# In steps 0 to 5 of each of four attentions, the unit of another product is issued before the turning of the probabilities instead of behind it

## The chip, the cores and the metric

The kernel runs on one core of a Trainium2 chip. Its time is in device microseconds (us), for one launch with all inputs in HBM. The engines are named as the profile names them: PE (TensorE, the matmuls), PEld (its weight loads), ACT (ScalarE), DVE (VectorE), POOL (GpSimd), SP (SyncE, which only issues DMAs here). Each engine takes its instructions in the order in which the program gives them and waits, where told to, for a semaphore to reach a count.

## The reference, cut to what matters

Two blocks of a small transformer run one after the other on x (256 tokens of width 1024): two layers with DeepNorm and a convolving feed-forward, then an attention layer and a gated linear recurrence. There are four attentions of 8 heads each, here called MLA, MoBA, SWA and FGT. All four have the same core; they differ in what is added to the scores. Cut to that core:

```
s = einsum('bhqd,bhkd->bhqk', q, k) * scale + (mask | alibi | relative bias | decay)
p = masked_softmax(s)                 # causal; SWA: a window of 128, with a sink
o = einsum('bhqk,bhkd->bhqd', p, v)
y = merge_heads(o) @ w_o              # SWA and FGT: their heads joined, times silu(gate), @ w_out
```

In block one, x = layer_norm(alpha * x + mod * y) follows, and modulation vectors come from c_act @ mod_w, a large matrix read once.

## The kernel before, in words

Every engine's program is written out by hand, in order; no scheduler moves anything. Weights stream from HBM in chunks, and a chunk is used in two halves, called units. For each unit ACT writes a rounded copy (`w_hi`, line 1058) and DVE the rest (`w_lo`, line 1572); a ring of six units lies between them and PE. A product is done as three matmuls, high by high, high by low and low by high (lines 529 to 531 and 535 to 537), so a unit is 12 or 24 matmuls.

An attention runs as a pipeline over heads in steps t = 0 to 9 (lines 659 to 690). In step t PE issues

- the scores of head t+1 (lines 652 and 655), into one of two banks of PSUM; for that it waits until DVE is through with head t-1 (`shifted`);
- the turning (transposes) of the probabilities of head t-1 into bank 2 (line 671), behind a wait for `prob_ready`, which ACT gives, and for the copy of the turn before (`probT_ready`);
- the product of head t-2 with its values into bank 3 (lines 685 and 687), behind a wait for that head's copy, and for bank 3 to be read: `o_ready` of the head before in MLA and MoBA, `pair_read` at every second head in SWA and FGT;
- `beside(t)`: one unit of some other product, so that PE is not idle while the softmax goes on.

ACT's step t (lines 1183 to 1230) is, in this order: the copy of the turned head t-1 (line 1195); the two exponentials of head t+1 (lines 1202 and 1204); `w_hi` of a unit five ahead; the attention's own side work (copies out of PSUM); the copy of the output of head t-2 (line 1216, or 1221 for a pair); the scaling of the probabilities of head t+1 (lines 1228 and 1230). DVE's step t (lines 1808 to 1848) is: add mask or bias and take the row maxima of head t+1 (lines 1821 and 1823), `shifted` (line 1832), `w_lo` of a unit, the reciprocals (line 1842), in MLA and MoBA the low part `o_lo` of the output of head t-2 (line 1846), and then what the attention gives it besides, mostly one or two steps of the modulation sum (lines 1599 and 1602).

What `beside` is:

- MLA: t = 0 and 1 two units of the key and value product (with a small swap in t = 1, line 848); t = 2 nothing; t = 3 `fold(1)`, which adds up the modulation (lines 596 and 601) into banks 4 to 7; t = 4 to 8 one unit each of the output projection, in t = 4 behind a wait until DVE has read all of the fold (`fold_summed`).
- MoBA: t = 0 to 5 the six units of input chunks 9 to 11; t = 6 to 9 units of the output projection, in t = 6 behind a wait until ACT has copied chunk 11 (`turn_read` 12). The scores of head 6, in step 5, wait until it has copied chunk 10 (`turn_read` 11); ACT does that in its step 4 (line 1368).
- SWA: t = 0 to 9 units of five chunks of the FGT inputs.
- FGT: t = 0 to 5 six units of the gates; t = 6 `fold(9)`; t = 7 and 8 units of the output projection.

Of the kernel before, what the change touches and what calls it, by code (L numbers as in the profile page):

```python
# [203 lines left out]
def build(nc, w, consts, out):  # L204
# [29 lines left out]
    with ExitStack() as ctx:  # L234
# [5 lines left out]
        def sem(name):  # L240
            if name not in sems:
                sems[name] = ctx.enter_context(nc.semaphore(name))
            return sems[name]
# [47 lines left out]
        def head_cols(t, n):  # L291
            return t[:, n * CAUSAL:(n + 1) * CAUSAL]
# [227 lines left out]
        def _(pe):  # L520
# [124 lines left out]
            def score(kind, scores, h):  # L645
                g = HEAD[kind] + h
                if h >= 2:
                    pe.wait_ge(sem("shifted"), g - 1)
                b = bank[h % 2]
                ops = scores(h)  # L650
                for i, (q, k) in enumerate(ops):
                    pe.matmul(b[:, 0:P], q[:, 0:P], k[:, 0:P], start=i == 0, stop=i == len(ops) - 1,
                              skip_group_check=True)
                for i, (q, k) in enumerate(ops):
                    ins = pe.matmul(b[:, P:CAUSAL], q[:, P:S], k[:, 0:S], start=False, stop=i == len(ops) - 1,  # L655
                                    skip_group_check=True)
                ins.then_inc(sem("scores"), 1)

            def attention(kind, scores, value, pair, beside):

                h0 = HEAD[kind]
                for t in range(HEADS + 2):
                    if t + 1 < HEADS:
                        score(kind, scores, t + 1)
                    if 1 <= t <= HEADS:
                        g = h0 + t - 1
                        pe.wait_ge(sem("prob_ready"), g + 1)
                        if t >= 2:
                            pe.wait_ge(sem("probT_ready"), g)
                        for i in range(3):  # L670
                            ins = pe.transpose(bank[2][:, i * P:(i + 1) * P],
                                               prob[:, (g % SD) * CAUSAL + i * P:(g % SD) * CAUSAL + (i + 1) * P],
                                               ident)
                        ins.then_inc(sem("prob_turned"), 1)
                    if t >= 2:
                        h = t - 2
                        g = h0 + h
                        pe.wait_ge(sem("probT_ready"), g + 1)
                        if pair and h >= 2 and h % 2 == 0:
                            pe.wait_ge(sem("pair_read"), outs0[kind] + h // 2)  # L680
                        if not pair and h:
                            pe.wait_ge(sem("o_ready"), g)
                        dst = bank[3][:, 0:S]
                        pt = head_cols(probT, g % 2)
                        pe.matmul(dst, value(h, 0), pt[:, 0:S], start=not (pair and h % 2), stop=False,  # L685
                                  skip_group_check=True)
                        ins = pe.matmul(dst[:, P:S], value(h, 1), pt[:, S:CAUSAL], start=False, stop=True,
                                        skip_group_check=True)
                        ins.then_inc(sem("head_out"), 1)
                    beside(t)  # L690

            outs0 = {"mla": 0, "moba": 8, "swa": 0, "fgt": 4}

# [216 lines left out]

            score("mla", mla_scores, 0)
            attention("mla", mla_scores, mla_value, False, mla_beside)
            out_projection("mla_o", 2)
            norm_turns(0)
# [32 lines left out]
            def moba_value(h, t):  # L947
                if h == 6 and t == 0:
                    pe.wait_ge(sem("turn_read"), 12)
                return vtile(t, h)  # L950

            attention("moba", moba_ready, moba_value, False, moba_beside)
            out_projection("moba_o", 6, (0, 1))
            norm_turns(2)
# [25 lines left out]

            score("swa", swa_scores, 0)
            attention("swa", swa_scores, lambda h, t: vtile(t, h // 4 * 2 + h % 2), True, swa_beside)
            turn_chunk(("b_v", 1))
            turn_chunk(("a_gate", 0))
# [1288 lines left out]
```

## Time and profile before

| | us |
|---|---|
| time, median of 3 runs (lowest, highest) | 955.88 (954.54, 957.18) |
| the profiled execution, its own time | 952.38 |
| its span, first to last instruction | 950.6 |
| PE busy | 845.1 (89%) |
| DVE busy | 739.1 (78%) |
| ACT busy | 525.3 (55%) |

The chain that ended last runs 61% of the span through PE, 20% through DVE and 10% through ACT. In the trace MLA's steps lie from about 95 to 149 us, MoBA's from 420 to 472, SWA's from 726 to 772 and FGT's from 785 to 832. In a row of the timeline the first number is the start, the second how long it took to the last of the merged instructions, and what stands in brackets is how long the engine was idle before it, with the instruction that released it.

### The profile page before, as it was taken

How to read it: one execution, taken by the hardware profiler on the slowest of the kernel's cores; microseconds unless marked ns; L12 is line 12 of the kernel's file. 1: busy time of each engine (PE TensorE's matmuls, PEld its weight loads, DVE VectorE, ACT ScalarE, POOL GpSimd, SP SyncE). 2: the span in 40 equal slices, each digit the busy share in tenths (PEclk: the TensorE clock that was granted, in tenths of full speed). 3: DMA queues.
4: the chain of work that ended last, by engine and by line, in shares of the span. 5: the costliest groups of instructions: out<-in, count | busy, mean ns of one | idle time of the engine just before them, and what ended most of it. 6: DMA issues, size and time to landing. Idle time of an engine off the chain costs nothing.

```text
span 950.6 us, 14975 instructions
## 1 busy us (share of the span) xinstructions
PE 845.1 (89%) x5749; PEld 777.3 (82%) x5749; DVE 739.1 (78%) x1153; ACT 525.3 (55%) x899; POOL 81.0 (9%) x118
## 2 busy tenths in 40 slices
PE   0487699999999999998899999999878999998886
PEld 0377577999999988988689999999768999888874
DVE  3879777888788778777787888677678856688886
ACT  0355655654544547447474435444473867666783
POOL 1000110002000000013000021110000000000120
PEclk9998999999999999999999999999999999999999
DMA  8966646677978764993847689987534775437331
GB/s 327 303 216 242 252 155 200 199 266 255 344 264 325 273 222 152 385 368 120 295 166 282 231 262 293 267 259 245 179 110 135 256 261 171 139 127 244 134 133 44
DMA packets 122678, 216.31 MB, mean 228 GB/s; under 512 B 12235, under 2 KB 97975, under 8 KB 115440
## 3 DMA queue, kind: packets, MB, share of 16 engines
q1 hardware_dynamic: 106828, 134.79, 42.6%
q0 software_dynamic: 12960, 72.46, 22.1%
q10 hardware_dynamic: 2820, 8.11, 2.7%
q8 instruction: 46, 0.75, 0.3%
q14 instruction: 24, 0.20, 0.1%
HBM read 214.18 MB, written 1.15 MB: 227 GB/s over the span
## 4 chain that ended last, share of the span: by engine, by line
PE 61%; DVE 20%; ACT 10%; issue 5%; DMA 3%; SPq 0%; DVEq 0%; ACTq 0%
PE bank L529 11%; PE bank L531 11%; PE bank L530 11%; PE bank L535 7%; PE bank L537 7%; PE bank L536 7%; DVE w_lo L1572 4%; DVE modsum L1602 3%; DMA raw<-in_mod_w 2%; ACT w_hi L1058 2%; ACT kk L1125 1%; PE bank L655 1%; PE bank L601 1%; PE bank L685 1%; DVE kk L2165 1%
## 5 line engine op out<-in xcount | busy, mean ns | idle before, releaser
L529 PE MATMUL bank<-h_hi,w_hi 128*128 128x256 f32 (+2 forms) x1184 | 342.1, 289 | 21.4 <-DVE h_lo L1725 9.2
L1572 DVE TENSOR_TENSOR w_lo<-raw,w_hi 128x1024 fp32r<-128x1024 f32 (+2 forms) x250 | 291.8, 1204 | 65.4 <-ACT w_hi L1058 65.0
L530 PE MATMUL bank<-h_lo,w_hi 128*128 128x256 f32 (+2 forms) x1184 | 337.7, 285 | 0.0
L531 PE MATMUL bank<-h_hi,w_lo 128*128 128x256 f32 (+2 forms) x1184 | 337.5, 285 | 0.0
L1058 ACT ACTIVATE w_hi<-raw 128x1024 fp32r<-128x1024 f32 (+2 forms) x250 | 249.7, 1028 | 88.9 <-PE bank L531 28.3
L529 PEld LDWEIGHTS bank<-h_hi,w_hi 128*128 128x128 f32 (+2 forms) x1184 | 228.6, 193 | 27.6 <-issue 21.5
L530 PEld LDWEIGHTS bank<-h_lo,w_hi 128*128 128x128 f32 (+2 forms) x1184 | 228.9, 193 | 1.4 <-issue 0.5
L531 PEld LDWEIGHTS bank<-h_hi,w_lo 128*128 128x128 f32 (+2 forms) x1184 | 228.6, 193 | 0.2
L535 PE MATMUL bank<-w_hi,o_hi 128*128 128x512 f32 x312 | 125.5, 402 | 6.1 <-ACT vv L1368 4.6
L537 PE MATMUL bank<-w_hi,o_lo 128*128 128x512 f32 x312 | 122.2, 392 | 0.0
L536 PE MATMUL bank<-w_lo,o_hi 128*128 128x512 f32 x312 | 122.2, 392 | 0.0
L1602 DVE SCALAR_TENSOR_TENSOR modsum<-modraw,small,modsum 128x2048 f32<-128x2048 f32 (+1 forms) x45 | 90.7, 2015 | 6.0 <-DMA modraw<-in_mod_w 2.7
L535 PEld LDWEIGHTS bank<-w_hi,o_hi 128*128 128x128 f32 x312 | 59.1, 189 | 19.7 <-ACT vv L1368 4.8
L537 PEld LDWEIGHTS bank<-w_hi,o_lo 128*128 128x128 f32 x312 | 58.8, 189 | 12.8
L536 PEld LDWEIGHTS bank<-w_lo,o_hi 128*128 128x128 f32 x312 | 59.1, 189 | 11.5 <-issue 0.5
L471 POOL DMA_DIRECT2D modraw<-in_mod_w x52 | 28.0, 538 | 385.9 <-DVE modsum L1602 134.6
L1249 ACT ACTIVATE kk<-kk 128x512 f32<-128x512 f32 x22 | 13.9, 632 | 67.1 <-DVE kk L1873 67.1
L471 POOL DMA_DIRECT2D modraw<-in_ada_w x32 | 17.5, 547 | 383.9 <-DVE modsum L1602 200.4
L1602 DVE SCALAR_TENSOR_TENSOR of<-modraw,small,of 128x2048 f32<-128x2048 f32 (+1 forms) x21 | 41.9, 1994 | 3.9 <-DMA modraw<-in_mod_w 1.4
L1255 ACT ACTIVATE o_hi<-kk 128x512 fp32r<-128x512 f32 x22 | 13.9, 632 | 45.8 <-DVE kk L1877 45.8
L1244 ACT ACTIVATE kk<-bank,cols 128x256 f32<-128x256 f32 x44 | 22.4, 560 | 28.8 <-PE bank L531 28.7
L1202 ACT ACTIVATE prob<-prob,stat 128x128 f32<-128x128 f32 x32 | 12.8, 401 | 31.6 <-DVE stat L1832 21.4
(274 smaller groups left out, 1157.4 us busy)
## 6 DMA issues: line engine op xcount, KB each, us to landing
raw<-in_ffn_w_in SPq DMA_DIRECT2D x88, 512.0 KB, 6.0
modraw<-in_mod_w POOLq DMA_DIRECT2D x36, 1024.0 KB, 6.4
raw<-in_ffn_w_out SPq DMA_DIRECT2D x44, 512.0 KB, 7.4
modraw<-in_ada_w POOLq DMA_DIRECT2D x16, 1024.0 KB, 5.3
raw<-in_attn_w_in SPq DMA_DIRECT2D x26, 512.0 KB, 5.4
raw<-in_moba_w_in SPq DMA_DIRECT2D x24, 512.0 KB, 8.6
modraw<-in_mod_w POOLq DMA_DIRECT2D x16, 512.0 KB, 4.3
modraw<-in_ada_w POOLq DMA_DIRECT2D x16, 512.0 KB, 4.6
```

What stands on the lines that cost most here:

```text
L471: pool.dma_start(modraw[:, slot, at:at + src.shape[1]], src).then_inc(sem(f"mod_in{slot}"), 16)
L529: pe.matmul(dst, cut(hi(u)), a_hi, start=first, stop=False, skip_group_check=True)
L530: pe.matmul(dst, cut(hi(u)), a_lo, start=False, stop=False, skip_group_check=True)
L531: return pe.matmul(dst, cut(lo(u)), a_hi, start=False, stop=last, skip_group_check=True)
L535: pe.matmul(dst, a_hi, cut(hi(u)), start=first, stop=False, skip_group_check=True)
L536: pe.matmul(dst, a_hi, cut(lo(u)), start=False, stop=False, skip_group_check=True)
L537: return pe.matmul(dst, a_lo, cut(hi(u)), start=False, stop=last, skip_group_check=True)
L1058: act.activation(hi(v), raw_unit(v), ACT.Copy).then_inc(sem("w_hi_ready"), 1)
L1244: act.activation(tiles(conv, s, s + 1), bank[0][:, t * S:(t + 1) * S], ACT.Identity, bias=cb[:, f:f + 1], scale=w2[:, 2 * FT + f:2 * FT + ...
L1249: act.activation(tiles(gated, s, s + 2), tiles(conv, s, s + 2), ACT.Gelu_apprx_tanh).then_inc(sem("ff_gelu"), 1)
L1572: dve.tensor_tensor(lo(v), raw_unit(v), hi(v).bitcast(F32), ALU.subtract).then_inc(sem("w_lo_ready"), 1)
L1602: ins = dve.scalar_tensor_tensor(acc, src, ck, acc, ALU.mult, ALU.add)
```

## The change

In `attention` of PE's program, `beside(t)` is called right behind the scores for t below 6 and at the step's end from 6 on. Nothing else differs; ACT's, DVE's, POOL's and SP's instructions stand as before.

```
                     if t + 1 < HEADS:
                         score(kind, scores, t + 1)
+                    if t < 6:
+                        beside(t)
                     if 1 <= t <= HEADS:
                         g = h0 + t - 1
                         pe.wait_ge(sem("prob_ready"), g + 1)
...
                         ins.then_inc(sem("head_out"), 1)
-                    beside(t)
+                    if t >= 6:
+                        beside(t)
```

First place, PE in MLA, from the end of `fold(1)` (step 3) to the first matmul of step 4's unit. L652 and L655 are scores, L671 (after: L673) the turn, L685 and L687 (after: L687 and L689) the product with the values, L601 the fold, L535 the unit. Before:

```order
L601 MATMUL bank<-cst,modsum 128x128 x3
L652 MATMUL bank<-kk,qz 128x128 [waits shifted]
L652 MATMUL bank<-of 128x128
L655 MATMUL bank<-kk,qz 128x256
L655 MATMUL bank<-of 128x256
L671 MATMUL bank<-cst,prob 128x128 [waits probT_ready,prob_ready]
L671 MATMUL bank<-cst,prob 128x128 x2
L685 MATMUL bank<-probT,vv 128x256 [waits o_ready,probT_ready]
L687 MATMUL bank<-probT,vv 128x128
```

And after:

```order
L601 MATMUL bank<-cst,modsum 128x128 x3
L673 MATMUL bank<-cst,prob 128x128 [waits probT_ready,prob_ready]
L673 MATMUL bank<-cst,prob 128x128 x2
L687 MATMUL bank<-probT,vv 128x256 [waits o_ready,probT_ready]
L689 MATMUL bank<-probT,vv 128x128
L652 MATMUL bank<-kk,qz 128x128 [waits shifted]
L652 MATMUL bank<-of 128x128
L655 MATMUL bank<-kk,qz 128x256
L655 MATMUL bank<-of 128x256
L535 MATMUL bank<-w_hi,o_hi 128x512 [waits w_lo_ready,o_ready,w_hi_ready,fold_summed]
```

The turn of head 2 and the product of head 1 went from ahead of the fold to behind it, and only step 4's scores now stand between them and the unit that waits for `fold_summed`.

Second place, PE in MoBA around step 6, where the order goes back. Before, the end of step 5's unit, then step 6 up to its unit:

```order
L537 MATMUL bank<-w_hi,h_lo 128x256
L652 MATMUL bank<-kk,qz 128x128 [waits shifted]
L655 MATMUL bank<-kk,qz 128x256
L671 MATMUL bank<-cst,prob 128x128 [waits probT_ready,prob_ready]
L671 MATMUL bank<-cst,prob 128x128 x2
L685 MATMUL bank<-probT,vv 128x256 [waits o_ready,probT_ready]
L687 MATMUL bank<-probT,vv 128x128
L535 MATMUL bank<-w_hi,o_hi 128x512 [waits w_lo_ready,o_ready,w_hi_ready,turn_read]
```

And after:

```order
L537 MATMUL bank<-w_hi,h_lo 128x256
L673 MATMUL bank<-cst,prob 128x128 [waits probT_ready,prob_ready]
L673 MATMUL bank<-cst,prob 128x128 x2
L687 MATMUL bank<-probT,vv 128x256 [waits o_ready,probT_ready]
L689 MATMUL bank<-probT,vv 128x128
L652 MATMUL bank<-kk,qz 128x128 [waits shifted]
L655 MATMUL bank<-kk,qz 128x256
L673 MATMUL bank<-cst,prob 128x128 [waits probT_ready,prob_ready]
L673 MATMUL bank<-cst,prob 128x128 x2
L687 MATMUL bank<-probT,vv 128x256 [waits o_ready,probT_ready]
L689 MATMUL bank<-probT,vv 128x128
L535 MATMUL bank<-w_hi,o_hi 128x512 [waits w_lo_ready,o_ready,w_hi_ready,turn_read]
```

The turn of head 4 and the product of head 3 moved behind step 5's unit, so two turns and two products follow each other with only the scores of head 7 between them.

## Rows read from the trace of the kernel before

**Rows 1.** The page's first part: busy time, share, instructions of PE.

```profile
PE 845.1 (89%) x5749; PEld 777.3 (82%) x5749; DVE 739.1 (78%) x1153; ACT 525.3 (55%) x899; POOL 81.0 (9%) x118
```

**Rows 2.** Waits of PE, whole span: total us, times, longest.

```profile
PE bank L652 <- ACT kk L1321: 5.3, 1, 5.3
...
PE bank L685 <- DVE o_lo L1846: 3.3, 3, 1.5
PE bank L671 <- ACT prob L1230: 3.2, 3, 1.7
```

**Rows 3.** Timeline of MLA, steps 3 to 5 (start us, us, what, [idle before]).

```profile
119.61 0.49 ACT L1195 ACTIVATE probT<-bank 128x384 f32<-128x384 f32 x1 [1.79 <-PE bank L671]
...
121.31 0.42 DVE L1846 TENSOR_TENSOR o_lo<-bank,o_hi 128x256 fp32r<-128x256 f32 x1
...
122.24 0.69 DVE L1617 TENSOR_TENSOR grow<-bank,grow 128x512 f32<-128x512 f32 x1 [0.51 <-PE bank L596]
...
123.71 1.28 DVE L1620 TENSOR_REDUCE modc<-bank 128x4 f32<-128x512 f32 x2
123.77 0.39 PE L652 MATMUL bank<-kk,qz 128*128 128x128 f32 x2
...
125.08 0.49 PE L671 MATMUL bank<-cst,prob 128*128 128x128 f32 x3
...
125.61 0.49 ACT L1195 ACTIVATE probT<-bank 128x384 f32<-128x384 f32 x1 [3.61 <-PE bank L671]
...
125.98 0.47 PE L535 MATMUL bank<-w_hi,o_hi 128*128 128x512 f32 x1
...
128.84 0.38 PE L652 MATMUL bank<-kk,qz 128*128 128x128 f32 x2
```

**Rows 4.** Timeline of MLA, ends of steps 5 and 7.

```profile
132.91 1.04 ACT L1058 ACTIVATE w_hi<-raw 128x1024 fp32r<-128x1024 f32 x1
...
134.25 0.42 DVE L1846 TENSOR_TENSOR o_lo<-bank,o_hi 128x256 fp32r<-128x256 f32 x1 [1.05 <-ACT o_hi L1216]
...
140.89 0.67 PE L685 MATMUL bank<-probT,vv 128*128 128x256 f32 x2 [1.48 <-DVE o_lo L1846]
```

**Rows 5.** Timeline of MoBA, steps 5 and 6.

```profile
444.01 0.57 ACT L1368 ACTIVATE kk<-bank 128x512 f32<-128x512 f32 x1
...
444.72 0.46 PE L652 MATMUL bank<-kk,qz 128*128 128x128 f32 x2 [0.71 <-ACT kk L1368]
...
445.98 0.49 ACT L1195 ACTIVATE probT<-bank 128x384 f32<-128x384 f32 x1 [0.44 <-PE bank L671]
...
448.45 0.40 ACT L1202 ACTIVATE prob<-prob,stat 128x128 f32<-128x128 f32 x1 [1.98 <-DVE stat L1832]
...
449.31 0.39 PE L652 MATMUL bank<-kk,qz 128*128 128x128 f32 x2
...
456.71 0.79 PE L535 MATMUL bank<-w_hi,o_hi 128*128 128x512 f32 x1 [4.57 <-ACT vv L1368]
...
460.91 0.49 PE L671 MATMUL bank<-cst,prob 128*128 128x128 f32 x3
```

**Rows 6.** Timeline of SWA, copy and product in step 6.

```profile
756.38 0.36 ACT L1221 ACTIVATE of<-bank 128x256 f32<-128x256 f32 x1
...
757.37 0.60 PE L685 MATMUL bank<-probT,vv 128*128 128x256 f32 x2
```

**Rows 7.** Timeline of FGT, steps 5 and 6.

```profile
811.00 0.49 ACT L1195 ACTIVATE probT<-bank 128x384 f32<-128x384 f32 x1 [1.50 <-PE bank L671]
...
813.95 0.49 ACT L1230 ACTIVATE prob<-prob,stat 128x256 f32<-128x256 f32 x1
...
814.33 0.39 PE L652 MATMUL bank<-kk,qz 128*128 128x128 f32 x2
...
816.16 0.49 ACT L1195 ACTIVATE probT<-bank 128x384 f32<-128x384 f32 x1 [1.72 <-PE bank L671]
```

**Rows 8.** Window in MoBA: us, busy PE, PEld, DVE, ACT, POOL, clock, DMA, GB/s.

```profile
456.20:459.60 3.40, 2.89 (x7) 2.31 (x8) 2.64 (x3) 1.42 (x4) 0.00 (x0) 0.50 0.59 247
```

More of the change, by code:

```diff
@@ L664, in attention @@
                         score(kind, scores, t + 1)
+                    if t < 6:
+                        beside(t)
                     if 1 <= t <= HEADS:
@@ L689, in attention @@
                         ins.then_inc(sem("head_out"), 1)
-                    beside(t)
+                    if t >= 6:
+                        beside(t)
             outs0 = {"mla": 0, "moba": 8, "swa": 0, "fgt": 4}
```

## The prediction

> **What bounds the kernel now.** I read the page's first part, then the waits of PE, then the timeline of each attention on PE, ACT and DVE together, then the granted clock in windows. The first part says that PE works for 89% of the span [rows 1], so what counts is whether PE waits more or less, and the attentions are the only places that the change touches. In the waits, the reader is to see how little there is to win: PE waited 3.2 us in all for probabilities to turn, and 3.3 us for `o_lo`, which frees bank 3; the largest single wait in an attention, 5.3 us in MLA before the scores of head 4, is for a copy by ACT and stands ahead of `beside` in both orders [rows 2]. In the timeline the reader is to see who waits otherwise: ACT. It was idle 1.79 and 3.61 us in MLA, and 1.50 and 1.72 us in FGT, for PE's turn [rows 3, 7], since each ACT step begins with the copy of the turned head. A turn that comes later delays the whole ACT step behind it: exponentials, `w_hi`, side copies, output copy, scaling.
>
> **The change part by part.** Nothing is added or removed; PE issues the same matmuls. Taken as a ring, a step was scores, turn, product, unit, and is now scores, unit, turn, product. So against the turns the scores come one unit earlier, which gives the softmax more time, and against the scores the turn comes one unit later. The wait for probabilities gets more cover. Three things pay for it: what hangs on the copy of the turned head, the fold in MLA, and step 6, where the order goes back and no unit stands between two turns. No DMA moves on its queue: SP waits for `w_lo` and POOL for the modulation sum, both on DVE, and ACT's and DVE's orders are unchanged.
>
> Durations, from MLA: scores 1.31 (123.77 to 125.08), turn and product 0.90 (to 125.98), unit 2.86 (to 128.84); ACT's copy starts 0.53 behind the turn's start (125.08 to 125.61); from that copy to `o_lo` 1.70 (119.61 to 121.31) [rows 3], and about 1.0 more in a step in which ACT also makes a `w_hi` (1.04) [rows 4].
>
> *MLA, steps 3 and 4.* The 5.3 us wait stays; the fold then runs ahead of the turn of head 2, and as the work is the same, scores 5 start at 123.77 as before. The turn now starts 0.90 ahead of that, at 122.87. Copy 123.40, `o_lo` of head 1 at 125.10, done 125.52. DVE reads the fold only behind it: two additions of 0.69 and a pair of reductions of 1.28 [rows 3], done at 128.2; before, the same reads ended at 124.99 and the unit of step 4, which waits for them, could start at 125.98 at once. Now PE reaches that unit at 125.08 and waits 3.1 us. The unit ends at 131.06, turn and product at 131.96, against 128.84: **+3.1**. Queued behind the waiting unit is the turn of head 3, so ACT gets its next copy late too, and nothing makes up for it.
>
> *MLA, steps 6 and 7.* Step 5 at the durations above ends at 137.03 (its turn starts at 136.13), scores 7 at 138.34, the turn of head 5 at 138.67. The product of head 4 then needs bank 3 read, which had a unit to happen under before. The copy starts at 136.66, `o_lo` of head 3 at 139.4, done 139.8: PE waits 1.1. That `o_lo` stood at 134.25 and is 5.1 later. The wait of 1.48 in front of the product of head 5 [rows 4] hangs on the next round behind it on DVE (two modulation steps, maxima, then ACT and `o_lo`), which starts from there: 140.89 becomes 146.0. From here on PE goes from unit to unit as before. MLA: **+5.1**.
>
> *MoBA.* Through step 4 PE runs up to one unit ahead. Then the scores of head 6 wait for ACT's copy of chunk 10, and that copy's place, 444.01, is set by ACT and DVE, not by PE; so scores 6 start at 444.72 as before [rows 5], and the idle time before them grows from 0.71 by a unit to about 3.8. From 444.72 to scores 7 at 449.31 stands the same work, but the turn of head 4 is at its end: 449.31 - 0.90 = 448.41, its copy at 448.94 instead of 445.98, 2.96 later. ACT had 1.98 idle behind that copy before the exponentials at 448.45, so 1.0 is left over; it passes through the exponentials, `o_lo` of head 3, the next modulation step and the copy of chunk 11 to the unit of step 6, which waited for that copy 4.57 until 456.71 [rows 5]. MoBA: **+1.0**.
>
> *SWA.* PE's lead ends at the product of head 4, which waits for the output copy of a pair. ACT makes that copy at 756.38 (0.36) by its own order, so the product can start at 756.8 rather than 757.37 [rows 6]: **-0.5**. The waits at the first turns that go away earlier are inside that and not counted again.
>
> *FGT.* PE hardly waits here. Step 5's turn moves from the head of its unit to its end, 0.90 ahead of scores 7 at 814.33: 813.43, copy at 813.96 instead of 811.00, 2.96 later. ACT was idle 1.72 before its next copy at 816.16 [rows 7]; 1.2 is left, less about 0.1 by which instructions overlap. It goes by the exponentials and reciprocals of head 7 to DVE's reading of `fold(9)` and so to the units of step 7. FGT: **+1.1**.
>
> *The clock.* Two new idle stretches of PE appear, 3.1 us in MLA and 3.8 in MoBA. Behind the 4.57 us in MoBA the granted clock was 0.50 (of two levels, 1.2 and 2.4 GHz) for 3.4 us [rows 8], and the unit that ran there took from 456.71 to 460.91, 4.20 instead of 2.86 [rows 3, 5]: a price of 1.34. No row shows an idle stretch of just 3.1 or 3.8 us. The bounds are no fall (0) and a fall behind each (2.7). I take one fall, for the stretch in MoBA, the nearer to 4.57: **+1.3**. The Trainium skill ("TensorE: Matmul & The Clock Gate", section "HAM oscillation — how this bites in real kernels") describes bursts of matmuls parted by waits, each of which starts cold again; by that rule both stretches would be paid, and the sum below would be +9.4 and the time 965.3.
>
> The sum is +5.1 + 1.0 - 0.5 + 1.1 + 1.3 = **+8.0 us**. Downstream of each attention PE works without a wait for long, so I carry it whole. The profiled execution took 952.38 (span 950.6 and 1.8 around it), 3.5 below the median of the three runs; added to that execution it gives 960.4, added to the median 955.88 it gives 963.9.
>
> **The rivals.**
> *Faster.* PE keeps its lead: the waits for probabilities (3.2) and the one third of the `o_lo` waits that lies in a unit's reach (1.0) go, and nothing replaces them: -4.2, 951.7. For it: these are the waits that the new order covers. The place that decides is step 4's unit in MLA: if the fold is read by the time PE gets there (125.1 in the old trace's time), the loss falls away. Against it: `o_lo` of head 1 and the turn ahead of it stand before the fold in DVE's and PE's orders.
> *No change.* PE waits 3.1 in MLA, but ACT and DVE have enough idle time behind it to catch up, so that the 1.48 already there absorbs about half, step 6 is free, and MoBA's and FGT's 1.0 vanish in ACT's idle time: +1.6 - 0.5, 957.0. For it: ACT is busy 55% of the span. Against it: ACT waits in the same step for PE's turn, and slack is counted above.
> *Slower still.* The clock falls behind both new stretches and stays low for two such stretches each time, four prices of 1.34 instead of one: +6.7 + 5.4 = +12.1, 968.0. For it: a fall has been seen in MoBA itself. Against it: 3.1 us is well below 4.57.
> That the change does nothing is excluded by the order of the matmuls.
>
> **How the numbers follow.** Forecast 0.68, slower still 0.15, no change 0.12, faster 0.05. A measurement of this kernel tells 0.3%, 2.9 us, from no change: 953.0 to 958.8. Slower by more holds the forecast, the slower rival and a little of the third: 0.85; the same 0.10; faster 0.05. The range begins under the forecast without a clock fall and with MLA's +3.1 alone (955.9 + 3.1 - 0.5 + 1.0 = 959.5), into the no-change case, at 957.5, and ends past the slower rival, at 968.5.
>
> **What would show it.** Right: in MLA a wait of about 3 us in front of the first matmul of step 4's unit, released by DVE's reductions of the fold; in step 6 a wait of about 1 us for `o_lo`; in MoBA about 3.8 us in front of scores 6, released by ACT's copy; the waits for probabilities in steps 1 to 5 gone; ACT waiting for the turn longer in FGT. Wrong: if PE reaches step 4's unit in MLA with the fold read; if scores 6 in MoBA start early, so that the lead is kept; or if MLA's end, from the span's start, moves by less than 3 us.

## The result: 9.8 us slower, and the profile after

The changed kernel takes 964.99 us (median; 963.59 to 966.77) against 955.21 for the kernel before, 9.8 more. The ratio is 1.0107, with a 95% interval of 1.0090 to 1.0125, so +8.6 to +11.9 us (10.2 by the ratio itself). The forecast was 963.9. The profiled execution took 964.88 (span 963.1).

The first part of the profile's page stands against [rows 1], and the waits of PE (total, times, longest) against [rows 2]:

```profile
PE 853.5 (89%) x5749; PEld 785.1 (82%) x5749; DVE 739.5 (77%) x1153; ACT 524.3 (54%) x899; POOL 80.9 (8%) x118
```

```profile
PE bank L535 <- DVE modc L1623: 2.6, 1, 2.6
PE bank L687 <- DVE o_lo L1849: 2.1, 1, 2.1
```

The second is of MLA alone, its two new waits. PE is busy 8.4 us longer with the same 5749 matmuls: that is no added work, and the mean granted clock of the execution is 0.966 (0.982 before). The waits for turned probabilities (3.2 us) are gone. In their place stands a wait of 2.6 in front of a unit, for DVE's reduction of the fold. Counted from the scores of head 4 to the second fold (L601 with `kk`), MLA took 32.74 us before:

```profile
116.03 0.77 PE L652 MATMUL bank<-kk,qz 128*128 128x128 f32 x2 [5.34 <-ACT kk L1321]
...
148.77 1.04 PE L601 MATMUL bank<-cst,kk 128*128 128x128 f32 x8
```

In the changed kernel it takes 39.09, from 116.83 to 155.92. The timeline of its steps 3 and 4 (start, us, what, [idle before]) shows how it comes about:

```profile
116.83 0.76 PE L652 MATMUL bank<-kk,qz 128*128 128x128 f32 x2 [5.34 <-ACT kk L1324]
...
119.52 3.46 PE L596 MATMUL bank<-modsum,ones 128*128 128x512 f32 x4
...
123.69 0.49 PE L673 MATMUL bank<-cst,prob 128*128 128x128 f32 x3
...
124.22 0.49 ACT L1198 ACTIVATE probT<-bank 128x384 f32<-128x384 f32 x1 [5.60 <-PE bank L673]
...
125.88 0.42 DVE L1849 TENSOR_TENSOR o_lo<-bank,o_hi 128x256 fp32r<-128x256 f32 x1
...
126.22 1.28 DVE L1620 TENSOR_TENSOR grow<-bank,grow 128x512 f32<-128x512 f32 x2
127.42 1.28 DVE L1623 TENSOR_REDUCE modc<-bank 128x4 f32<-128x512 f32 x2
...
128.75 0.50 PE L535 MATMUL bank<-w_hi,o_hi 128*128 128x512 f32 x1 [2.60 <-DVE modc L1623]
...
133.21 0.49 PE L673 MATMUL bank<-cst,prob 128*128 128x128 f32 x3
```

Read it from the bottom: the unit waits for DVE; DVE reads the fold only behind `o_lo`; `o_lo` needs ACT's step, which was idle 5.60 (1.79 in [rows 3]) because the turn now stands behind the fold. And the unit itself takes 4.46 us, from 128.75 to 133.21, instead of 2.86: the clock fell. MLA's steps 6 and 7, against [rows 4], and the second fold:

```profile
141.40 0.42 DVE L1849 TENSOR_TENSOR o_lo<-bank,o_hi 128x256 fp32r<-128x256 f32 x1 [1.05 <-ACT o_hi L1219]
...
141.93 0.67 PE L687 MATMUL bank<-probT,vv 128*128 128x256 f32 x2 [0.88 <-issue]
...
148.04 0.67 PE L687 MATMUL bank<-probT,vv 128*128 128x256 f32 x2 [2.11 <-DVE o_lo L1849]
...
155.92 1.04 PE L601 MATMUL bank<-cst,kk 128*128 128x128 f32 x8
```

The profile puts the 0.88 down to nothing that it sees ("issue"), but `o_lo`, for which that product waits, ended at 141.82, just ahead of it.

In MoBA the scores of head 6 start where ACT's copy lets them, 30.98 us behind the first scores in both kernels, but after an idle stretch of 3.48 instead of 0.71 [rows 5]:

```profile
451.88 0.76 PE L652 MATMUL bank<-kk,qz 128*128 128x128 f32 x2 [3.48 <-ACT kk L1371]
...
457.89 0.49 PE L673 MATMUL bank<-cst,prob 128*128 128x128 f32 x3
458.42 0.49 ACT L1198 ACTIVATE probT<-bank 128x384 f32<-128x384 f32 x1 [5.73 <-PE bank L673]
...
461.60 0.67 PE L687 MATMUL bank<-probT,vv 128*128 128x256 f32 x2 [1.57 <-DVE o_lo L1849]
...
467.05 0.79 PE L535 MATMUL bank<-w_hi,o_hi 128*128 128x512 f32 x1 [4.57 <-ACT vv L1371]
```

The turn follows the scores by 6.01 us. Before it was 0.73, from 444.72 in [rows 5] to

```profile
445.45 0.49 PE L671 MATMUL bank<-cst,prob 128*128 128x128 f32 x3
```

and ACT's idle time before its copy grows from 0.44 to 5.73. In SWA the product of head 4 waits for the pair's copy, as forecast, and in FGT the copy of head 4 comes 30.21 us behind the first scores instead of 27.35, and no longer leaves ACT any idle time before the next one (1.72 in [rows 7]):

```profile
767.41 0.37 ACT L1224 ACTIVATE of<-bank 128x256 f32<-128x256 f32 x1
...
767.92 1.19 PE L687 MATMUL bank<-probT,vv 128*128 128x256 f32 x2 [2.21 <-ACT of L1224]
...
773.04 0.49 PE L673 MATMUL bank<-cst,prob 128*128 128x128 f32 x3
...
826.01 0.49 ACT L1198 ACTIVATE probT<-bank 128x384 f32<-128x384 f32 x1 [1.68 <-PE bank L673]
...
829.17 0.48 ACT L1198 ACTIVATE probT<-bank 128x384 f32<-128x384 f32 x1
```

Windows of the changed kernel (us, busy PE, PEld, DVE, ACT, POOL, granted clock, DMA, GB/s) at the three new idle stretches. Behind each of them PE ran at the lower level, in MLA after a first 0.70 us of the unit at the upper one:

```profile
128.75:129.45 0.70, 0.70 (x3) 0.60 (x4) 0.66 (x2) 0.00 (x0) 0.00 (x0) 1.00 0.00 0
129.40:132.50 3.10, 3.10 (x9) 2.43 (x8) 2.67 (x7) 0.00 (x0) 0.53 (x1) 0.52 0.27 48
451.00:456.80 5.80, 4.92 (x21) 4.77 (x22) 4.53 (x8) 1.69 (x5) 1.71 (x2) 0.50 0.12 18
767.90:770.80 2.90, 2.88 (x11) 2.72 (x12) 2.29 (x7) 2.90 (x10) 0.00 (x0) 0.50 0.98 348
```

### The profile page after: what moved, and what is told of

The parts are those of the page before. It is cut to its first block, busy times and chain, and to the rows that moved or that the text cites. A ratio compares the mean times of both kernels' runs of the same rounds, so it can differ in the third digit from the quotient of the medians.

```text
span 963.1 us, 14975 instructions
## 1 busy us (share of the span) xinstructions
PE 853.5 (89%) x5749; PEld 785.1 (82%) x5749; DVE 739.5 (77%) x1153; ACT 524.3 (54%) x899; POOL 80.9 (8%) x118
## 4 chain that ended last, share of the span: by engine, by line
PE 62%; DVE 20%; ACT 9%; issue 5%; DMA 2%; SPq 0%; DVEq 0%; ACTq 0%
PE bank L529 11%; PE bank L530 11%; PE bank L531 11%; PE bank L535 7%; PE bank L536 7%; PE bank L537 7%; DVE w_lo L1575 4%; DVE modsum L1605 3%; DMA raw<-in_mod_w 2%; ACT w_hi L1061 1%; ACT kk L1128 1%; PE bank L601 1%; ACT prob L1207 1%; DVE kk L2168 1%; PE bank L655 1%
## 5 line engine op out<-in xcount | busy, mean ns | idle before, releaser
L535 PE MATMUL bank<-w_hi,o_hi 128*128 128x512 f32 x312 | 126.4, 405 | 7.9 <-ACT vv L1371 4.6
L535 PEld LDWEIGHTS bank<-w_hi,o_hi 128*128 128x128 f32 x312 | 59.5, 191 | 21.9 <-ACT vv L1371 4.8
L1198 ACT ACTIVATE probT<-bank 128x384 f32<-128x384 f32 x32 | 15.5, 484 | 44.4 <-PE bank L673 44.4
```

What stands on the lines that cost most here:

```text
L535: pe.matmul(dst, a_hi, cut(hi(u)), start=first, stop=False, skip_group_check=True)
L1198: act.activation(head_cols(probT, g % 2), bank[2][:, 0:CAUSAL], ACT.Copy).then_inc(sem("probT_ready"), 1)
```

## The experiments

Stage times below run, in MLA, from the scores of head 4 to the second fold (32.74 before, 39.09 after); in MoBA, from the first scores to step 6's unit (42.97 and 46.15); in FGT, from the first scores to the second half of `fold(9)` (34.90 and 35.56). Times are ratios to the kernel before in the same set of runs, also given in us. A stage's length is that of the one profiled execution: with the old order, MoBA's came out at 42.94 to 42.97 and FGT's at 34.89 or 34.90 in every run, but MLA's at 32.1 to 32.9 over five runs, so MLA's stage is good to about 0.4.

**One attention at a time.** The condition in `attention`, with the unit at the step's end wherever it is false:

```
+                    early = kind == "mla" and t < 6            # e1_mla
+                    early = kind == "moba" and t < 6           # e2_moba
+                    early = kind in ("swa", "fgt") and t < 6   # e3_swa_fgt
```

> The new order in MLA alone, the other three attentions as before. Theory (the loss is the sum of local waits, and most of it is made in MLA): from the scores of head 4 to the second fold of the output, 32.74 us before and 39.09 in the changed kernel, takes 38.5 to 39.5; in front of the first matmul of step 4's unit stands a wait of about 2.6 us for DVE's reduction of the fold, and behind it a stretch at clock 0.50; the time is 5.5 to 7 us above the kernel before. Rival (what MLA loses is taken back by slack before the next wait, and the 9.8 us come from MoBA and from clock falls elsewhere): the stage takes as long but the time is 0 to 3 us above the kernel before.

> The new order in MoBA alone. Theory: scores 6 wait about 3.5 us for ACT's copy of chunk 10, the clock falls behind that wait, and the stage loses about 3 us up to the unit of step 6: the time is 2 to 4 us above the kernel before. Rival (MoBA loses only what ACT's late copy passes on, +1.0, and the clock fall in it is only moved from one place to another): +0 to +1.5 us.

> The new order in SWA and FGT alone. Theory: SWA wins 0.3 to 0.5 us at the product of head 4 but may pay it back by a clock fall behind its wait for the pair copy (2.2 us in the changed kernel); FGT loses 0.7 to 1.1 through the later copy of head 4: together 0 to +1.5 us. Rival (the first turns that no longer wait give more than that, because the clock does not fall in SWA's first steps): -1 to -3 us.

Measured: MLA alone 1.0067 (1.0049 to 1.0085), +6.4; MoBA alone 1.0018 (1.0007 to 1.0030), +1.7; SWA and FGT alone 1.0015 (1.0004 to 1.0026), +1.4. The sum is 9.5, against 9.8 (10.2 by the ratio) for all four: the losses are local and add up. MLA's stage took 38.75, with the same wait in it. MoBA's time came out under the expected range and does not by itself exclude that run's rival; its stage, 45.23, is 2.26 longer than before, with the low clock behind scores 6 as an added fall, which does. That is less than in the changed kernel, since the clock was low there for a shorter time. FGT's was 35.56 again. The rivals of MLA alone and of SWA and FGT alone fall by their times.

**What in MLA costs.** First the fold back behind the turn, the rest as changed; then the fold early, but step 4's unit behind the turn again, in MLA alone:

```
+                    early = t < 6 and (kind, t) != ("mla", 3)  # e4_fold_behind
+                    early = kind == "mla" and t < 4            # e8_mla_4
```

> The changed kernel, but in MLA's step 3 the fold stands behind the turn and the product as before (steps 0 to 2, 4 and 5 keep the new order). Theory (the loss in MLA begins with the fold being read late by DVE): step 4's unit finds the fold read and does not wait, no clock fall there; step 6 still waits about 1 us for o_lo; from the scores of head 4 to the second fold 34.5 to 36 us instead of 39.1, and the time is 3 to 4.5 us below the changed kernel, so 5 to 7 above the kernel before. Rival (what costs is that the turns of steps 4 and 5 come a unit later, whatever the fold does): the wait comes back in steps 6 and 7 as longer waits for o_lo, the stage still takes 38 us or more and the time is within 1.5 us of the changed kernel.

> The new order in MLA's steps 0 to 3 alone: the fold stands ahead of the turn of head 2, but step 4's unit behind the turn of head 3 again. Theory (the fold is read late because DVE reads it behind o_lo of head 1, and PE waits for it wherever the unit stands; the turn of head 3 is just no longer held back): PE waits about 1.8 us before step 4's unit, for DVE's reduction; the waits for o_lo in steps 6 and 7 stay as before the change, and the stage from the scores of head 4 to the second fold takes 34.5 to 36 us (32.7 before, 38.8 to 39.1 with all six steps changed): +2 to +3.5 us. Rival (the late fold alone makes the loss): the stage takes 38 us or more, +5.5 to +7.

With the fold behind the turn: 1.0060 (1.0048 to 1.0072), +5.7, so 4.1 less than the changed kernel's 9.8. Step 4's unit does not wait; what is left are the two waits of steps 6 and 7, here with the second fold (L601):

```profile
136.65 0.67 PE L688 MATMUL bank<-probT,vv 128*128 128x256 f32 x2 [0.87 <-issue]
...
142.76 0.67 PE L688 MATMUL bank<-probT,vv 128*128 128x256 f32 x2 [2.12 <-DVE o_lo L1850]
...
150.63 1.04 PE L601 MATMUL bank<-cst,kk 128*128 128x128 f32 x8
```

The scores of head 4 started at 116.53, so the stage took 34.10, 1.4 over before. With the fold early and step 4's unit behind the turn: 1.0014 (1.0005 to 1.0023), +1.3. The unit still waits, but the turn of head 3 does not wait with it:

```profile
126.85 0.50 PE L535 MATMUL bank<-w_hi,o_hi 128*128 128x512 f32 x1 [1.41 <-DVE modc L1624]
...
142.70 0.67 PE L688 MATMUL bank<-probT,vv 128*128 128x256 f32 x2 [1.73 <-DVE o_lo L1850]
...
150.56 1.04 PE L601 MATMUL bank<-cst,kk 128*128 128x128 f32 x8
```

From 115.56 that is 35.00, +2.3. So of MLA's 6.35 the late fold by itself is 2.3, and the early units of steps 4 and 5 by themselves 1.4. Each is good to about 0.4 (see above). The remaining 2.65, a fall of the clock among them, come only where the two meet: a unit that waits, with the turn behind it. The wait was shorter than expected (1.41, not 1.8), and the time below the expected range; stage and time differ by 1.0, which the interval (+0.5 to +2.2) nearly covers.

**What the clock costs.** The changed kernel, with 24 transposes of a constant, which nothing reads, in front of both new waits; they write bank 2 once its last turn is copied:

```
+            def idle(count, copied=0):
+                if copied:
+                    pe.wait_ge(sem("probT_ready"), copied)
+                for _ in range(count):
+                    pe.transpose(bank[2][:, 0:P], ident, ident)
...
                 if t == 4:
+                    idle(24, HEAD["mla"] + 3)
                     pe.wait_ge(sem("fold_summed"), fold_n[0])
...
                 if h == 6:
+                    idle(24, HEAD["moba"] + 4)
                     pe.wait_ge(sem("turn_read"), 11)
```

> The changed kernel, with 24 transposes of a constant into bank 2 (nothing reads them) in front of the two new waits: step 4's unit in MLA and the scores of head 6 in MoBA. They take about 0.11 us each, so PE is busy through most of the 2.6 and 3.5 us and both waits end as before. Theory (the waits themselves cost about 3 us in MLA and nothing in MoBA; the falls of the clock behind them cost 1.6 and 1.5 to 2.4 on top): the clock stays at 1.00 behind both, step 4's unit takes 2.9 us instead of 4.5, the stretch from scores 6 to scores 7 in MoBA 4.6 instead of 7.0, and the time is 2.5 to 4 us below the changed kernel. Rival (the clock falls come anyway, at another place, since the number of falls in a run is set elsewhere): within 1 us of the changed kernel.

Measured: 1.0070 (1.0054 to 1.0086), +6.7, so 3.1 less than the changed kernel's 9.8, the two from different sets of runs and each good to about 1.6. The timeline (L650 the transposes, L680 the turns):

```profile
125.97 2.78 PE L650 MATMUL bank<-cst 128*128 128x128 f32 x24
...
131.64 0.49 PE L680 MATMUL bank<-cst,prob 128*128 128x128 f32 x3
...
146.46 1.06 PE L694 MATMUL bank<-probT,vv 128*128 128x256 f32 x2 [2.11 <-DVE o_lo L1858]
...
451.81 0.49 PE L659 MATMUL bank<-kk,qz 128*128 128x128 f32 x2 [0.56 <-ACT kk L1380]
...
455.43 0.49 PE L680 MATMUL bank<-cst,prob 128*128 128x128 f32 x3
```

Its windows, in the same columns as above:

```profile
126.00:132.00 6.00, 6.00 (x41) 5.19 (x40) 5.89 (x13) 0.60 (x2) 0.53 (x1) 1.00 0.06 8
146.50:149.60 3.10, 3.10 (x9) 2.54 (x10) 2.21 (x2) 1.75 (x4) 0.53 (x1) 0.52 0.15 61
451.90:456.40 4.50, 4.50 (x35) 4.40 (x36) 4.31 (x8) 1.25 (x5) 1.29 (x2) 1.00 0.04 9
```

Theory and rival are each half right. In MoBA the fall is gone, and the stage takes 43.67 instead of 46.15. In MLA the unit runs at full clock (128.74 to 131.64), and everything up to the product of head 5 is 1.5 us earlier, counted from the scores of head 4 (29.68, against 31.21; 24.86 before); but behind that product's wait of 2.11 the clock falls instead, and the stage ends at 39.18, as long as ever. The profiled execution, at 966.01, was the slowest of the six (960.14 to 966.01); whether the faster ones were spared that second fall is not shown. So without the clock MLA's waits cost 29.68 - 24.86 = 4.8, MoBA's late turn 0.7 (0.8 counted from scores 6).

**Whether the late turn or the slow clock costs in MoBA.** The new order in steps 0 to 4 only, so that the idle stretch stays and the turn comes right behind it:

```
+                    early = kind == "moba" and t < 5           # e7_moba_5
```

> The new order in MoBA's steps 0 to 4 alone; step 5's unit stands behind the turn and the product again, all else as before. It keeps the idle stretch before scores 6 (about 3.5 us), but the turn of head 4 comes right behind the scores. Theory (MoBA loses 0.8 by the late copy of head 4, and the rest by the clock behind the idle stretch): the 0.8 are gone and the clock's 1.5 to 2.4 stay partly, since the work behind scores 6 is half turn and product: from scores 0 to step 6's unit 43.5 to 45 us (42.97 before, 45.2 to 46.2 with all six steps changed), time +0.5 to +2. Rival (the late turn is what costs, the slow clock is hidden behind ACT): 43.0 us and +0 to 0.5.

Measured: 0.9998 (0.9989 to 1.0006), nothing. The rival was right:

```profile
445.15 0.61 PE L652 MATMUL bank<-kk,qz 128*128 128x128 f32 x2 [3.48 <-ACT kk L1372]
...
446.42 0.85 PE L674 MATMUL bank<-cst,prob 128*128 128x128 f32 x3
...
457.13 0.79 PE L535 MATMUL bank<-w_hi,o_hi 128*128 128x512 f32 x1 [3.93 <-ACT vv L1372]
```

The idle stretch is there, the clock is low (the turn takes 0.85 instead of 0.49), and yet from the scores of head 6 to step 6's unit it takes 11.98, as before (11.99). Set side by side over the runs, how far the turn of head 4 starts behind scores 6, and how long it takes from these to the unit:

| | turn behind scores 6 | later than before | scores 6 to unit | longer than before |
|---|---|---|---|---|
| before | 0.73 | | 11.99 | |
| steps 0 to 4 only | 1.27 | 0.54 | 11.98 | 0 |
| changed, waits filled | 3.62 | 2.89 | 12.78 | 0.79 |
| MoBA alone | 5.10 | 4.37 | 14.27 | 2.28 |
| changed | 6.01 | 5.28 | 15.17 | 3.18 |
| changed, MLA's fold behind the turn | 6.25 | 5.52 | 15.40 | 3.41 |

In the last four rows the loss is the lateness less 2.1, near ACT's idle time of 1.98 in [rows 5]. Here PE's idle time and the low clock cost nothing by themselves; what counts is when the turn comes, and the low clock costs by making it later (5.28 against 2.89 with the waits filled).

**Where the new order is free.**

```
+                    early = t < {"mla": 2, "moba": 5, "swa": 0, "fgt": 5}[kind]
```

> The new order only where it should be free: MLA's steps 0 and 1 (ahead of the fold), MoBA's and FGT's steps 0 to 4 (so that the turn of head 4 is again right behind the scores of head 6), SWA as before. Theory (what the new order costs is paid only where a wait of PE or the hand-back to the old order stands ahead of a turn that ACT is waiting for; the late turns of the other steps are covered): MLA, MoBA and FGT take as long as before the change, FGT's fold(9) 34.9 us behind its first scores instead of 35.56, the time within 1.5 us of the kernel before. Rival (each late turn costs a little, and step 5 only shows the sum): FGT stays 0.5 us or more longer, and the time is +1.5 to +3.

Measured: 0.9999 (0.9987 to 1.0012). MoBA's stage took 42.95 and MLA's 32.59, as before, and FGT's 34.89, so its 0.66 belongs to step 5 alone: the late turns of steps 1 to 4 cost nothing. But the new order wins nothing there either. SWA with the new order in fewer steps was not run.

**A version that beats both.** What the idle transposes do for the kernel before, in its own waits: first at four places (44 before the scores of head 4 in MLA, 36 before step 6's unit in MoBA, 8 and 14 before the first turns in MoBA and SWA), then at two of them, then at one:

```
                 if h == 4:
+                    idle(30, HEAD["mla"] + 2)      # 44 in e6, none in e11
                     pe.wait_ge(sem("q_rotated"), 2)
...
                     if t == 6:
+                        idle(36, HEAD["moba"] + 6)
                         pe.wait_ge(sem("turn_read"), 12)
```

> The kernel before (old order everywhere), with such transposes in front of the waits that it has itself: 44 before the scores of head 4 in MLA (5.3 us), 36 before step 6's unit in MoBA (4.6), 8 and 14 before the first turns in MoBA (1.1) and SWA (1.7). Theory (a fall of the clock behind an idle stretch is a price of its own, beside the wait): no fall behind them; MLA's fold and the work around it run at full clock, but what is won there is partly lost at the next o_lo wait; MoBA's step 6 unit takes 2.9 instead of 4.2: the time is 1.5 to 4 us below the kernel before. Rival (the falls are filled up by the wait that follows, or come elsewhere): 0 to -1 us.

> The kernel before with the idle transposes at two places only: 30 before the scores of head 4 in MLA (so that they no longer overrun the wait by a microsecond) and 36 before step 6's unit in MoBA; none at the first turns. Theory: no fall of the clock behind either, MLA's stage from its first scores to the second fold 1 to 3 us shorter, MoBA's step 6 unit 2.9 instead of 4.2 us, SWA's fall stays where it was: -2.5 to -4 us against the kernel before, and below the 954.1 of the version with four fills. Rival (part of the gain is lost in the next waits for o_lo, or the falls come behind those): -0.5 to -2.

> The kernel before with 36 idle transposes before step 6's unit in MoBA alone. Theory: the fall of the clock behind the 4.57 us goes, the unit takes 2.9 instead of 4.2 to 4.6 us and nothing waits behind it: -1.3 to -1.7 us. Rival (a fall comes at a later wait instead, as in MLA): -0.5 to +0.5.

Measured: four places 954.14, 0.9977 (0.9968 to 0.9986), -2.2; two places 952.81, 0.9968 (0.9956 to 0.9979), -3.1; MoBA alone 954.49, 0.9982 (0.9965 to 0.9999), -1.7. With two fills:

```profile
112.57 3.47 PE L650 MATMUL bank<-cst 128*128 128x128 f32 x30 [1.53 <-ACT probT L1204]
116.39 0.46 PE L659 MATMUL bank<-kk,qz 128*128 128x128 f32 x2 [0.35 <-ACT kk L1330]
...
455.21 0.50 PE L535 MATMUL bank<-w_hi,o_hi 128*128 128x512 f32 x1 [0.64 <-ACT vv L1377]
...
458.09 0.49 PE L678 MATMUL bank<-cst,prob 128*128 128x128 f32 x3
```

MoBA's unit takes 2.88 (4.20 in the profile of the kernel before, 4.2 to 5.3 over the other runs with the wait unfilled and the old order in step 5), and MLA from its first scores to the second fold 52.09 (53.92 before, 53.3 to 54.1 over the others). That is 1.3 and 1.8 against the kernel before, together 3.1, as measured; but the two profiled executions, 952.60 and 952.38, took the same time, since that of the kernel before was one of its fastest (median 956.14), at a mean granted clock of 0.982 against 0.977. So the profile shows where time is won, and the runs how much. With 44 transposes the scores of head 4 came about a microsecond late, and MLA won only 1.5; in SWA there was no fall at the first turn, but one came behind a pair's copy instead (0.67 from 748.5 to 752.5), and the stage did not get shorter (37.34 from its first scores to the turn of head 6, 35.85 before). The kernel with two fills has the lowest median of all measured here, though its interval overlaps those of the other two, and it has the old order.

## Why the prediction was right, step by step

The direction, the places and the order of size were right: 963.9 forecast, 964.99 measured, +8.0 against +9.8. The term that was mis-sized is the clock, and that the sum came so near is partly luck: the waits were forecast 0.8 too high (6.7 against 5.9) and the clock too low by 2.6 or more. The steps, first without the clock, then the clock by itself (in MLA and MoBA from the profiles of the kernel before, the changed kernel and the one with waits filled; in SWA against the run with MoBA alone):

| | forecast | measured | by |
|---|---|---|---|
| MLA, waits | +5.1 | +4.8 | product of head 5, waits filled |
| MoBA, late turn | +1.0 | +0.8 | table above, waits filled |
| SWA, product of head 4 | -0.5 | -0.4 | see below |
| FGT, late turn | +1.1 | +0.66 | four runs alike, 34.90 to 35.56 |
| clock | +1.3 | +5.5 | MLA 1.5, MoBA 2.4, SWA 1.6 |

- *MLA.* The wait for the fold was forecast at 3.1 and stood at 2.60; step 6's at 1.1, and stood at 0.88. `o_lo` gated the product of head 5 as forecast. That the fold's early place starts the loss is shown by the two experiments on it, and so is the forecast's next sentence, that the turn queued behind the waiting unit hands it on: with the turn ahead of the unit again, 35.00 instead of 38.75.
- *MoBA.* That scores 6 would start no sooner, and the idle stretch grow, was right: the start held to the hundredth of a microsecond (30.98 behind the first scores in both), and the idle stretch was 3.48. (The forecast's 3.8 was a slip: 0.71 and a unit of 2.86 make 3.57.) ACT's slack of 1.98 was the right measure.
- *SWA.* From the first scores to the product of head 4 it took 31.08 in the changed kernel and 31.51 in the run with MoBA alone changed, where SWA has the old order and the clock stayed up: the 0.4 was won. It is small beside the spread of the eight profiled executions with the old order and no fill there (31.31 to 32.32). Behind its wait the clock fell, and the turn of head 6 came at 36.20 instead of 35.04. All four profiled executions with the new order have it at 36.05 or later, the eight with the old at 34.84 to 35.85. The wait in the run with MoBA alone, and the clock behind it:

```profile
751.51 0.67 PE L688 MATMUL bank<-probT,vv 128*128 128x256 f32 x2 [2.12 <-ACT of L1225]
```

```profile
751.60:754.60 3.00, 3.00 (x24) 2.95 (x25) 2.40 (x7) 3.00 (x10) 0.00 (x0) 1.00 0.99 363
```

  The step's own number was right and its sign for the kernel was not, because the clock was weighed for two stretches only. No run fills that wait in the changed kernel, so the clock's price in SWA is a comparison of executions and not an experiment.
- *FGT.* Too high by 0.4. ACT took 3.16 from the copy of head 4 to the next one, where 3.44 less 0.1 had been allowed, so that next copy was 0.86 late, and DVE's first reading of `fold(9)` moved by 0.67. The place was right, as the run with steps 0 to 4 shows.
- *The clock* is the term that was mis-sized, +1.3 for +5.5. "One fall, in MoBA" became three falls, and in MoBA the price was not the 1.34 of a unit in a free place: the slow unit stands ahead of the turn, so ACT got all of it. In MLA the clock fell 0.7 us into the unit, in MoBA and SWA the work behind the wait began at the lower level. The rule of the Trainium skill ("TensorE: Matmul & The Clock Gate", section "HAM oscillation — how this bites in real kernels"), that bursts parted by waits start cold, was nearer than the choice made: behind both stretches the clock was low, though in MLA not from the burst's first matmul. That the time by that rule, 965.3, is close to the one measured is luck in part, since it prices the clock at 2.7.

These terms sum to 11.4, inside the measured +8.6 to +11.9 but above its middle. They come from single executions, and that of the kernel before was a fast one: the profiled pair differs by 12.5 in all, the medians by 9.8. Taking the other terms, +5.9, from the 9.8 leaves 3.9 for the clock, so by these two ways it cost 3.9 to 5.5, not 1.3. How much of it is due to the chance of one execution stays open, since the falls do not come at the same places each time: the run with MoBA alone paid 1.5 there, the changed kernel 2.4, and the kernel before had a fall of its own at SWA's first turns, so that within the profiled pair that turn of head 6 came only 0.35 later. The slower rival (+12.1) is nearer in its mechanism than its chance of 0.15 said; the two that had the waits covered or caught up fall by the waits themselves.

## What to carry over

In a pipeline where one engine's short step (here the turn) releases a long chain on others, do not put work that can wait, or run slow, ahead of that step without counting what follows: whatever stands behind it inherits the wait, less the slack of the engine it feeds, which can be read from the idle time in front of that engine's next instruction. Price a moved unit by that slack, and price the steps where an order begins, ends or meets another stage's wait, since the steps between were free here. And when a change opens an idle stretch on TensorE, count a clock fall behind each one before choosing not to.

## What the runs showed of the hardware

- The clock did not follow the length of a wait alone. A wait of nearly the same length was followed by the lower clock in one run and not in another: `o_lo`'s 2.11 in MLA, by 0.52 with the waits filled, but by 1.00 in the changed kernel (148.10 to 151.10); the pair copy's 2.21 in SWA by 0.50 in the changed kernel, and a wait of 2.12 there by 1.00 (751.60 to 754.60) with MoBA alone changed. With MLA's first fall filled, another came at the next wait.
- Transposes that nothing reads held the clock: with two fills it stood at 1.00 from 112.6 to 123 us (first row), where the kernel before had 0.50 from 115.1 to 121.7 (second row):

```profile
112.60:123.00 10.40, 10.05 (x68) 8.44 (x69) 6.08 (x20) 6.39 (x19) 1.05 (x2) 1.00 0.57 198
```

```profile
115.10:121.70 6.60, 5.67 (x17) 4.53 (x18) 2.48 (x10) 4.81 (x15) 0.53 (x1) 0.50 0.46 145
```

  The Trainium skill ("TensorE: Matmul & The Clock Gate", section "Part 4: PE-mode transpose") says that transposes (here MATMUL rows in the trace like any other) do not count as busy in the same way; as to holding the clock these runs, with f32 transposes, differ from that, and the measurement decides. Whether transposes alone would also raise it is not shown: the clock was at 1.00 when these began.
